# Which down pieces fill the spare column tiles of the third gate-up stage, the order of the weight loads, and the place of the turned copies

## The diff under test

The spare tiles of the third stage now take five pieces of each of the first four down blocks (three at even k, two at odd k: 20 pieces) where they took three pieces of each of eight (24). The sixth piece of these blocks is done in the down stage, ahead of blocks 4 to 7. The third turn moves behind block 11. The loads are reordered to match, and ScalarE copies the turned result of the stage before ahead of the SiLU of a stage.

```diff
+DRANK = (0, 4, 1, 5, 2, 6, 3, 7, *range(8, NF))
 def down_tile(u, f):
     if u < 4:
         return u
     if u == 4:
         return 2 if f < 8 or f % 2 else 0
-    if f < 16:
-        return 1 if f < 8 else 3
     return 3 if f % 2 else 1
 def down_rank(f):
-    if f < 16:
-        return 4 * ((f % 8) // 2) + 2 * (f // 8) + f % 2 + 1
-    return f + 1
+    return DRANK.index(f) + 1
...
                 for q in range(4):
                     moe_gu(v, w, 8 + q)
-                    moe_d(v, w, (2 * q, 2 * q + 1))
-                moe_d(v, w, range(8, 11))
-                for q, fs in enumerate(((11, 12), (13, 14, 15), (16, 17, 18), (19, 20, 21))):
+                    moe_d(v, w, (q,))
+                moe_d(v, w, range(4, 8))
+                for q, fs in enumerate(((8, 9, 10), (11, 12, 13), (14, 15, 16, 17), (18, 19, 20, 21))):
                     if not last:
                         moe_gu(v + 1, w + 1, q)
                     moe_d(v, w, fs)
...
                         if s_ == 2:
                             if k == 0:
                                 pe.wait_ge(mt_ready.sem, 3 * v + 1)
-                            d_arrived(v, k)
-                            for u in (1, 2, 3):
-                                moe_down(k, u)
+                            if k % 2 == 0:
+                                d_arrived(v, k // 2)
+                            for u in (4, 5) if k % 2 else (1, 2, 3):
+                                moe_down(k // 2, u)
...
-                          start=(f == 0 or (f == 8 and u >= 4 and down_tile(u, 0) != t)),
+                          start=(f == 0 or (u == 4 and t == 0 and f == 8) or (u == 5 and t == 3 and f == 1)),
...
                 pe.wait_ge(mt_ready.sem, 3 * v + 2)
-                for i in range(8):
-                    if i == 4:
-                        pe.wait_ge(mav_ready.sem, 9 * v + 9)
-                        moe_turn(v, 2)
-                    d_arrived(v, 8 + i)
-                    moe_down(i, 0)
-                    moe_down(i, 5)
-                    moe_down(i, 4).then_inc(md_used.sem, 1)
-                    moe_down(8 + i, 3)
-                    for u in (0, 1, 2, 5):
-                        moe_down(8 + i, u)
-                    if i % 2:
-                        moe_down(7 + i, 4).then_inc(md_used.sem, 1)
-                        moe_down(8 + i, 4).then_inc(md_used.sem, 1)
+                for f in (4, 6):
+                    p_ = f - 4
+                    d_arrived(v, f)
+                    moe_down(p_, 0).then_inc(md_used.sem, 1)
+                    for u in (1, 2, 3):
+                        moe_down(f, u)
+                    d_arrived(v, f + 1)
+                    moe_down(f, 0)
+                    moe_down(f, 5)
+                    moe_down(f + 1, 3)
+                    moe_down(f, 4).then_inc(md_used.sem, 1)
+                    moe_down(p_ + 1, 0).then_inc(md_used.sem, 1)
+                    for u in (1, 2, 5, 0):
+                        moe_down(f + 1, u)
+                    moe_down(f + 1, 4).then_inc(md_used.sem, 1)
+                down_pairs(v, 8, 12)
+                pe.wait_ge(mav_ready.sem, 9 * v + 9)
+                moe_turn(v, 2)
+                down_pairs(v, 12, 16)
                 if not last:
                     gather(v + 1)
                 pe.wait_ge(mt_ready.sem, 3 * v + 3)
-                for f in range(16, NF, 2):
+                down_pairs(v, 16, NF)
+
+            def down_pairs(v, f0, f1):
+                for f in range(f0, f1, 2):
                     for f_ in (f, f + 1):
                         d_arrived(v, f_)
                         for u in range(4):
                             moe_down(f_, u)
...
                     for s_ in range(3):
+                        if s_:
+                            turned(v, s_ - 1)
                         for b in range(NG):
...
-                        if s_:
-                            turned(v, s_ - 1)
                     turned(v, 2)
```

## The program it belongs to

```python
def expert_block(args):
    xb, e = args
    return (jax.nn.silu(xb @ w_gate[e]) * (xb @ w_up[e])) @ w_down[e]

ys = lax.map(expert_block, (xs, block_exp)).reshape(cap, dm)
ys = ys * slot_gate[:, None].astype(ys.dtype)
out = jax.ops.segment_sum(ys, slot_tok, num_segments=n_tok)
```

## Baseline

| | before |
|---|---|
| median of the timed runs | 1626.62 us |
| the profiled execution's own time | 1615.15 us |
| its span | 1613.4 us |
| PE busy | 1469.5 us (91%) |
| DVE, ACT, POOL busy | 443.1, 191.8, 212.8 us |
| HBM read | 346.20 MB |
| granted TensorE clock, mean | 0.969 |

### One profiled run, no edit

One profiled execution on the slowest core, in us unless ns is written; L12 is line 12 of the kernel. 1 busy time (PEld: TensorE's weight loads), 2 busy tenths in 40 slices (PEclk: granted clock), 3 DMA queues, 4 the chain that ended last, 5 costly groups with the idle time before them and its releaser, 6 DMA issues.

```text
span 1613.4 us, 22081 instructions
## 1 busy us (share of the span) xinstructions
PE 1469.5 (91%) x9618; PEld 704.7 (44%) x9618; DVE 443.1 (27%) x883; ACT 191.8 (12%) x406; POOL 212.8 (13%) x418
## 2 busy tenths in 40 slices
PE   7879898999998989798989989999899899898997
PEld 6657773444446857655333232233322322323222
DVE  7997752000002785931000101001001000010000
ACT  2122221000001313110000000000000000000000
POOL 5742258100001251200000000000000000000000
PEclk9899899999999989997999999999999999999999
DMA  5411012454534502025987879769878798798775
GB/s 197 158 53 54 27 40 84 149 151 149 153 94 144 184 27 80 27 95 200 402 334 299 313 284 388 311 258 393 309 274 327 288 368 314 277 388 307 273 302 171
DMA packets 91318, 348.75 MB, mean 216 GB/s; under 512 B 6736, under 2 KB 6736, under 8 KB 91216
## 3 DMA queue, kind: packets, MB, share of 16 engines
q1 hardware_dynamic: 91216, 347.27, 57.9%
HBM read 346.20 MB, written 1.05 MB: 215 GB/s over the span
## 4 chain that ended last, share of the span: by engine, by line
PE 70%; DVE 15%; DMA 10%; ACT 2%; issue 2%; POOL 1%; SPq 0%; ACTq 0%; DVEq 0%; POOLq 0%
PE ps L1172 31%; PE ps L1072 9%; DMA arena<-in_d_moe 9%; PE ps L1204 9%; PE ps L1099 5%; PE ps L789 3%; PE ps L1139 2%; PE ps L1036 2%; DVE arena L2056 1%; PE ps L928 1%; DVE arena L2038 1%; PE ps L918 1%; DVE arena L2039 1%; DVE arena L1935 1%; PE ps L1046 1%
## 5 line engine op out<-in xcount | busy, mean ns | idle before, releaser
L1204 PE MATMUL ps<-arena 128*32 128x512 f32 x1728 | 259.3, 631 | 43.7 <-DMA arena<-in_d_moe 43.7
L2258 DVE TENSOR_TENSOR arena<-arena,ps 128x256 f32<-128x256 f32 (+1 forms) x72 | 30.1, 420 | 472.6 <-ACT arena L1568 472.6
L1072 PE MATMUL ps<-guring,arena 128*128 128x512 f32 x352 | 154.7, 593 | 3.2 <-DVE arena L1812 1.8
L1204 PEld LDWEIGHTS ps<-arena 128*32 128x32 f32 x1728 | 65.8, 114 | 166.3 <-issue 100.9
L789 PE MATMUL ps<-arena,mring 128*128 128x256 f32 x576 | 133.7, 393 | 2.1 <-DVE arena L1812 2.1
L1172 PE MATMUL ps<-guring,arena 128*32 128x512 f32 x1056 | 128.2, 594 | 1.1 <-DVE arena L2258 0.7
L1172 PE MATMUL ps<-mring,arena 128*32 128x512 f32 x1056 | 128.2, 594 | 0.0
L1172 PE MATMUL ps<-e_all,arena 128*32 128x512 f32 x1056 | 127.8, 592 | 0.0
L1172 PE MATMUL ps<-arena 128*32 128x512 f32 x1056 | 127.8, 592 | 0.0
L789 PEld LDWEIGHTS ps<-arena,mring 128*128 128x128 f32 x576 | 113.1, 198 | 23.2 <-issue 3.5
L1072 PEld LDWEIGHTS ps<-guring,arena 128*128 128x128 f32 x352 | 65.9, 190 | 82.7 <-issue 80.7
(11 more groups left out here) (383 smaller groups left out, 1498.1 us busy)
## 6 DMA issues: line engine op xcount, KB each, us to landing
arena<-in_d_moe SPq DMA_DIRECT2D x144, 512.0 KB, 11.2
guring<-in_gu_moe SPq DMA_DIRECT2D x16, 2048.0 KB, 9.8
e_all<-in_gu_moe SPq DMA_DIRECT2D x16, 2048.0 KB, 9.2
mring<-in_gu_moe SPq DMA_DIRECT2D x16, 2048.0 KB, 10.0
arena<-in_gu_moe SPq DMA_DIRECT2D x16, 2048.0 KB, 10.5
mring<-in_mix_w SPq DMA_DIRECT2D x60, 516.0 KB, 4.4
guring<-in_gu_dense SPq DMA_DIRECT2D x44, 512.0 KB, 3.7
dring<-in_d_moe SPq DMA_DIRECT2D x32, 512.0 KB, 6.9
```

Source lines behind the costliest of these rows:

```text
L1072: ins = mm(ps[:, b, :], src[:, k, b * P:(b + 1) * P], w[:, kk_, :], start=(k == 0), stop=(k == KT - 1))
L1204: return mm(ps[32 * t:32 * t + 32, 3 + u // 4, :], mavT[:, s_, 2 * b + f % 2, 32 * j:32 * j + 32], dslots[f % R_MD][:, hf * 512:(hf + 1) * ...
L2258: tt_op(mav[rows, b, :], msil[rows, b, :], ps[rows, b, FC:2 * FC], ALU.mult) \
```

## A guess before measuring

TensorE was taken to set the experts' pace, with little DMA room. Copies -17, block waits -40.6, half clock -12, round +7, remaining waits +10 gave about -53, taken as -57 us: 1569 us, range 1553 to 1592.

## Timing with the edit

Change in run time: -3.3%.

The kernel after takes 1569.72 us in the median (1564.68 to 1572.65), against 1626.29 us before (1610.26 to 1631.12): ratio 0.9666, 95% interval 0.9594 to 0.9737.

What follows compares the result with a forecast made beforehand.

Steps and rivals of the forecast that it cites:

- The copies: Expert part: TensorE's waits for turned copies before second scatter and down stage go, about 17 us in all.
- The fear that the loads would eat this gain: Down stage: loads stay the limit, the copies' gain is waited away, extra round paid: 1634 us; chance of slower 0.03.
- The loads: Down stage: 40.6 us of waits for down blocks go, except 1 to 2 us per expert, 10 us in all.
- both halves are needed: Load queue: second 2 MB piece goes out during gate-up, and eight slots come free in about 6 us, not 15.
- The DMA budget: Per expert: 34.6 MB need about 89 us; last blocks arrive around 97 us of a 98 us period without waits.
- The half clock: Matmuls behind a down-block wait: about 1.7 us lost to half-clock work in each of seven experts, 12 us, goes.
- The extra round: Down stage: four fewer pieces in the spare tiles cost one more round of four, 0.86 us an expert, about 7 us.
- the 4 us on top: Total: sum of about -53 us, up to -65 as the three experts' periods are alike; -57 taken.

## Review

### Why the prediction was right, and in which steps it was not

**The main cause.** TensorE sets the pace of the experts, and one expert fell from 109.20 to 100.57 us because three losses went: 2.44 us of waits for ScalarE's turned copies, 4.15 us of waits for down weights (6.16 to 2.01 us), and 2.04 us in the rest (100.60 to 98.56 us), most of it work at half clock behind those waits. The weights were late because the one load queue stood 18.3 us at a down block whose slot was not free, with a 2 MB gate-up piece behind it whose slot was free for the last 13.5 us of them; DMA ran at a share of 0.58 meanwhile. With the loads in the new order and nothing else changed, the waits for down weights fell from 6.16 to 3.89 us, an expert took 105.68 us and the kernel 1596.73 us beside 1621.88 us. The rest of the gain in these waits needs the down slots freed earlier as well.

**The total** was forecast at 1569 us and came at 1569.72 us. One term of the sum was wrong and two were a little off, so a hit this close is luck in part.

**The copies, forecast at 17 us: right.** Moved ahead of the SiLU alone, they took 16.9 us off (1621.88 to 1604.94 us), and the waits for blocks hardly grew (43.7 to 46.0 us in all). The fear that the loads would eat this gain fell: TensorE, arriving sooner, also frees the down slots sooner, and the load of block 11 moved forward with it, from 50.9 us (1197.00 to 1247.87) to 48.2 us (1090.10 to 1138.26) after the expert's first scatter. Here are both orders, ScalarE's SiLU and copies in the second gate-up stage, before and then after; before, the scatter that needs the copies waited 1.3 us, and after it does not wait:

```profile
1220.73 0.38 ACT L1568 ACTIVATE arena<-ps 128x256 f32<-128x256 f32 x1 [0.47 <-PE ps L1172]
1221.01 0.58 ACT L1581 COPY arena<-ps 128x512 f32<-128x512 f32 x1
1221.48 0.39 ACT L1582 COPY arena<-ps 128x256 f32<-128x256 f32 x1
```

```profile
1189.71 0.58 ACT L1590 COPY arena<-ps 128x512 f32<-128x512 f32 x1 [12.75 <-PE ps L1192]
1190.19 0.38 ACT L1591 COPY arena<-ps 128x256 f32<-128x256 f32 x1
1198.46 0.38 ACT L1579 ACTIVATE arena<-ps 128x256 f32<-128x256 f32 x1 [7.89 <-PE ps L1171]
```

**The loads, from 40.6 us of waits down to 10: right in mechanism, a little high in size.** After, an expert waits 2.01 us for blocks, where 1 to 2 us were forecast, and all experts 14.8 us, where 10 were; 28.9 us of waits went (43.7 to 14.8 with the first expert counted whole) for 30.6 forecast. The reasoning that both halves are needed, the 2 MB piece issued in gate-up and the slots freed early, is what the runs show: the new queue order alone leaves 3.89 us of waits, together with the new choice of pieces and the down stage that goes with it 2.89, these pieces alone 6.19 (no gain), the whole change 2.01. With the queue order of before, the DMA starts the down stage with a 2 MB piece still to move, and slots freed early do not help; with the new order but slots that come free slowly, blocks 14 to 17 took 11.14 us to issue, and 2.81 us in the kernel after. The DMA budget held too: the last blocks were forecast about 97 us into an expert's period, and in the expert shown TensorE's last wait for a block ended 97.4 us after its first gate-up instruction (1155.73 to 1253.13 us).

**The half clock, forecast at 12 us: right in size.** TensorE's granted clock in the experts rose from 0.98 to 1.00 and its busy time fell by 13.5 us (798.16 to 784.68) with the same 6782 matmul instructions. The windows of the kernel before behind waits of 3.31, 3.07 and 2.80 us (the last three numbers are the granted clock, the DMA share and GB/s):

```profile
1279.09:1283.80 4.71, 4.71 (x28) 1.28 (x32) 0.00 (x0) 0.00 (x0) 0.00 (x0) 0.64 0.16 64
1152.74:1157.00 4.26, 4.26 (x28) 1.24 (x32) 0.00 (x0) 0.00 (x0) 0.00 (x0) 0.64 1.03 415
1042.06:1047.00 4.94, 4.94 (x24) 1.17 (x26) 0.00 (x0) 0.00 (x0) 0.00 (x0) 0.50 1.02 411
```

A mean of 0.50 is the whole stretch at 1.2 GHz of 2.4; the two of 0.64 are mixes of both levels. The Trainium skill ("TensorE: Matmul & The Clock Gate", "What's actually happening") says that the clock is gated to half by how busy the engine has been; the trace agrees in that half clock came behind idle time, though not behind all of it: in the kernel before, 8 of the 14 waits for blocks longer than 1.5 us were followed by it. By that, shortening a wait can pay more than the wait.

**The extra round, forecast at 0.86 us per expert, 7 us in all: wrong.** The step counted pieces: four fewer in the spare column tiles are 112 for 108 in the down stage, 28 rounds of four for 27. But a piece is bound to its column tile, and what counts is the fullest tile. Before, each two passes of the down stage's first loop gave tiles 0 and 2 five pieces and tiles 1 and 3 four, so 18 pieces cost five rounds, not four and a half: 20 rounds for the loop, 29 with the nine behind it. After, the first two passes take four rounds each and the rest 21: 29 again. The traces agree: before, 36 pieces took 8.72 us from the start of the down stage to the third turn (1246.76 to 1255.48), ten rounds of 0.86 us and a little, and after, 52 pieces took 12.12 us (1223.52 to 1235.64), fourteen. Per expert, time less waits was 98.56 us after, and 98.48 us in the best expert with copies and order but without the pieces; put into the kernel before alone, the pieces took it from 100.60 to 100.78 us. So they cost 0.1 to 0.2 us, and not 0.86.

**How it added up.** The sum's terms were 17 us for the copies, 30.6 us for the waits for blocks (40.6 less 10 that stay), 12 us for the half clock, less 7 us for the round: 53 us, raised to 57 because the experts shown are alike. In the two profiles the experts' part fell by 59.9 us: 18.2 us of waits for copies (8.8 and 9.4 with the first expert), 28.9 us of waits for blocks (43.7 to 14.8), and 12.8 us that remain. So the round that cost next to nothing was made up in the forecast by the 4 us on top, and part of the closeness of the total is owed to that. Another part may be owed to the stretch ahead of the experts: the medians fell by 56.6 us, 3.3 less than the experts' part in these two profiles. The gain is not even either: 3.4 us in the first expert (123.46 to 120.04 from its first matmul to its first scatter), 8.6 us in each of the six in the middle, 4.8 us in the last, which has no next expert's weights to load.

### What to carry to other kernels

In a queue that issues in program order, a load that waits for its slot holds back every later load whose slot is free: look for stretches in which the queue is silent and the DMA share falls while a wait for weights comes later, and put the loads in the order in which their slots come free. Silence alone is no loss: the best kernel here is silent for 11.7 us with the DMA full. Order and slot release are two halves of one thing: undo either alone before deciding what it is worth, since one of them can measure as nothing (1.0026) and still be worth 2.74 us per expert once the other (here with the copies) is in place. A short copy that another engine waits for goes ahead of work in the same engine that starts only later; and in column-tiled work count the pieces of the fullest tile, not all pieces over four.

### What the runs showed of the hardware

- With loads always pending, DMA moved about 410 GB/s on one core: 375 to 416 over stretches of 10 us at a share of 1.02 or more in the experts of the seven profiles, 399 to 413 in the windows of the kernels before and after. The Trainium skill ("DMA: Bandwidth & Descriptors", "Where 436 GB/s comes from") gives 435 GB/s as the ceiling of the fabric and about 358 GB/s as one NeuronCore's half of what an HBM stack gives, and says that the latter binds loads from HBM; here the measurement decides: loads from HBM into SBUF ran well above 358.
- The half clock did not follow the length of a wait alone. In the kernel before, 40 instructions took 6.18 us behind a wait of 2.10 us (at 1061.74) and 4.50 us, full speed, behind one of 2.94 us (at 1171.97); behind 2.80 us (at 1042.06) the next 4.94 us ran wholly at 1.2 GHz, and behind 3.34 us (at 1479.83) the next 4.97 us wholly at 2.4 GHz. What decides between the two was not tried.
- The first half of the program, which has the same TensorE instructions in all seven kernels, ended between 745.8 and 755.3 us in seven profiles. That is more than half of what the copies gained, and it is why the experts were compared by their own stretches.
